# Expert and router weights laid out with consecutive rows per partition; their partner matrices read at a step of 8 or 4

## The diff under test

Partition p of a weight slot held rows p, 128 + p, 256 + p and so on: 8 runs of 2 KB for gate and up, 4 runs of 4 KB for down. Now it holds 8 (or 4) consecutive rows, one run of 16 KB. Chunk k then has the rows k, k + 8, k + 16, ... (or at a step of 4), so the matrix on the other side has to give the same columns: the transposes in `route` and the gather read `u2` at a step of 8 elements, and `hidden_T` reads `hh` at a step of 4. The router's weights are laid out in the same way. Matmul counts and shapes, bytes, slots and semaphores are as before. The weights of the mixer, of the modulation and of the pooling are not touched.

```diff
@@ -403,7 +403,10 @@
             w = {"g": w_gate, "u": w_up, "d": w_down}[kind]
             at = t * NE + e
             w = w[l, at] if isinstance(at, int) else w[l, bass.ds(at, 1)].rearrange("o a n -> (o a) n")
-            return w.rearrange("(k p) n -> p k n", p=P)
+            return w.rearrange("(p k) n -> p k n", p=P)
+
+        def spaced(a, step, at):
+            return a.rearrange("p (m k) -> p k m", k=step)[:, at, :]
 
@@ -783,7 +786,7 @@
                     for k in range(KC):
-                        last = tr(psum[2 * tt + k // 4][:, (k % 4) * P:(k % 4 + 1) * P], u2[:, tt, k * P:(k + 1) * P], ident)
+                        last = tr(psum[2 * tt + k // 4][:, (k % 4) * P:(k % 4 + 1) * P], spaced(u2[:, tt], KC, k), ident)
                     last.then_inc(s["u2T_ps"], 1)
@@ -818,7 +821,7 @@
                     for k in range(KC):
                         for tt in range(NT):
-                            last = mm(psum[2 + k // 4][:, (k % 4) * P:(k % 4) * P + CAP], u2[:, tt, k * P:(k + 1) * P],
+                            last = mm(psum[2 + k // 4][:, (k % 4) * P:(k % 4) * P + CAP], spaced(u2[:, tt], KC, k),
                                       Pg[:, tt, 0:CAP], start=tt == 0, stop=tt == NT - 1)
@@ -847,7 +850,7 @@
                     for cc in range(4):
-                        last = tr(psum[4][:, cc * P:cc * P + CAP], hh[0:CAP, cc * P:(cc + 1) * P],
+                        last = tr(psum[4][:, cc * P:cc * P + CAP], spaced(hh[0:CAP], 4, cc),
                                   cst[0:CAP, C_ID:C_ID + CAP])
@@ -1782,7 +1785,7 @@
-            pool.dma_start(wr, w_router.rearrange("(k p) e -> p k e", p=P)).then_inc(s_rt, 16)
+            pool.dma_start(wr, w_router.rearrange("(p k) e -> p k e", p=P)).then_inc(s_rt, 16)
```

## The computation

```python
def grouped_moe(u, w_router, b_router, w_gate, w_up, w_down):
    s = jax.nn.sigmoid(jnp.einsum('bld,de->ble', u, w_router))        # u: 256 x 1024
    ...                                                               # best group, best two experts in it -> gates
    for e in range(N_EXPERTS):
        h = jax.nn.silu(u @ w_gate[e]) * (u @ w_up[e])                # 1024 x 512 each
        y = y + gates[..., e:e + 1] * (h @ w_down[e])                 # 512 x 1024
    return y
```

## Baseline

| | |
|---|---|
| time, median of 3 runs | 1113.77 us (1109.98 to 1114.97) |
| profiled execution, span | 1110.3 us |
| PE busy | 1010.1 us (91%) |
| PEld busy | 768.3 us (69%) |
| DVE busy | 758.2 us (68%) |
| ACT busy | 589.2 us (53%) |
| chain that ended last | PE 80%, DVE 11%, DMA 3%, ACT 2% |
| DMA packets | 104628, 283.66 MB, of them 98432 of 2 KB to under 8 KB |
| transfers of w_gate, w_up, w_down | 32 of 2048 KB each; 9.5, 10.0, 9.4 us from issue to landing |

### Profiler output for the unedited kernel

One profiled execution on the slowest core, in us unless ns is written; L12 is line 12 of the kernel. 1 busy time (PEld: TensorE's weight loads), 2 busy tenths in 40 slices (PEclk: granted clock), 3 DMA queues, 4 the chain that ended last, 5 costly groups with the idle time before them and its releaser, 6 DMA issues.

```text
span 1110.3 us, 13081 instructions
## 1 busy us (share of the span) xinstructions
PE 1010.1 (91%) x4847; PEld 768.3 (69%) x4847; DVE 758.2 (68%) x948; ACT 589.2 (53%) x718; POOL 64.2 (6%) x83
## 2 busy tenths in 40 slices
PE   2899999989999879999999999768899999999992
PEld 0567765765566557888888888545788888888871
DVE  1523384771123557989989899547498998998984
ACT  2232251210235336877868777314387777786861
POOL 2100000003440100000000000020000000000000
PEclk9999999999889969999999999988899999999996
DMA  9967662555850497998989989704199899898931
GB/s 368 381 233 313 255 243 94 228 197 60 245 30 1 156 358 258 362 341 318 373 297 358 366 300 372 250 19 146 42 359 365 297 379 325 320 381 288 358 147 40
DMA packets 104628, 283.66 MB, mean 255 GB/s; under 512 B 3038, under 2 KB 4118, under 8 KB 98432
## 3 DMA queue, kind: packets, MB, share of 16 engines
q1 hardware_dynamic: 102256, 276.83, 67.6%
q0 software_dynamic: 2096, 5.59, 4.1%
q10 hardware_dynamic: 224, 0.56, 0.1%
HBM read 281.92 MB, written 1.05 MB: 255 GB/s over the span
## 4 chain that ended last, share of the span: by engine, by line
PE 80%; DVE 11%; DMA 3%; ACT 2%; issue 2%; DVEq 0%; ACTq 0%; POOLq 0%; POOL 0%; SPq 0%
PE bank L842 10%; PE bank L843 10%; PE bank L844 10%; PE bank L862 5%; PE bank L864 5%; PE bank L863 5%; PE bank L530 3%; DMA sb_ring<-in_w_mod 3%; PE bank L821 3%; PE bank L616 2%; PE bank L613 2%; PE bank L588 2%; PE bank L589 2%; PE bank L590 2%; PE bank L664 2%; DVE sb_split L1576 2%
## 5 line engine op out<-in xcount | busy, mean ns | idle before, releaser
L1576 DVE TENSOR_TENSOR sb_split<-sb_ring,sb_split 128x1024 fp32r<-128x1024 f32 x384 | 457.3, 1221 | 30.0 <-ACT sb_split L1145 10.7
L1145 ACT ACTIVATE sb_split<-sb_ring 128x1024 fp32r<-128x1024 f32 x384 | 406.6, 1063 | 122.7 <-PE bank L844 86.6
L842 PE MATMUL bank<-sb_split 128*128 128x512 f32 x512 | 203.9, 398 | 7.6 <-DVE sb_split L1598 5.1
L844 PE MATMUL bank<-sb_split 128*128 128x512 f32 x512 | 200.3, 391 | 0.0
L843 PE MATMUL bank<-sb_split 128*128 128x512 f32 x512 | 200.2, 391 | 0.0
L842 PEld LDWEIGHTS bank<-sb_split 128*128 128x128 f32 x512 | 96.5, 188 | 28.8 <-DVE sb_split L1598 5.4
L844 PEld LDWEIGHTS bank<-sb_split 128*128 128x128 f32 x512 | 96.6, 189 | 20.8
L843 PEld LDWEIGHTS bank<-sb_split 128*128 128x128 f32 x512 | 96.6, 189 | 19.0
L862 PE MATMUL bank<-sb_split 128*128 128x512 f32 x256 | 101.1, 395 | 5.1 <-DVE sb_split L1611 5.1
L863 PE MATMUL bank<-sb_split 128*128 128x512 f32 x256 | 100.3, 392 | 0.0
L864 PE MATMUL bank<-sb_split 128*128 128x512 f32 x256 | 100.3, 392 | 0.0
(11 more groups left out here) (242 smaller groups left out, 1265.0 us busy)
## 6 DMA issues: line engine op xcount, KB each, us to landing
sb_ring<-in_w_gate SPq DMA_DIRECT2D x32, 2048.0 KB, 9.5
sb_ring<-in_w_up SPq DMA_DIRECT2D x32, 2048.0 KB, 10.0
sb_ring<-in_w_down SPq DMA_DIRECT2D x32, 2048.0 KB, 9.4
sb_ring<-in_w_mod SPq DMA_DIRECT2D x24, 2048.0 KB, 12.1
sb_ring<-in_w_in SPq DMA_DIRECT2D x8, 2048.0 KB, 17.7
sb_ring<-in_w_out SPq DMA_DIRECT2D x2, 2048.0 KB, 12.4
sb_mixer_arena<-in_rpb POOLq DMA_DIRECT2D x32, 64.0 KB, 6.1
sb_h<-in_x SPq DMA_DIRECT2D x1, 1024.0 KB, 6.7
```

The costliest lines, as they stand in the source:

```text
L842: mm(bank, x_hi[:, k, :], hi, start=k == 0, stop=False)
L844: last = mm(bank, x_lo[:, k, :], hi, start=False, stop=k == KC - 1)
L1145: A(w_hi[q], slot(n)[:, q * PW:(q + 1) * PW], ACT.Copy).then_inc(sems["hi"], 1)
L1576: V.tensor_tensor(w_lo[q], slot(n)[:, q * PW:(q + 1) * PW], w_hi[q].bitcast(F32), ALU.subtract).then_inc(sems["lo"], 1)
```

## Expected

TensorE was taken to bound both expert stages, with weight transfers off the path. Strided reads by the gather and transposes were to add 0 to 3 us if nearly free, giving 1115 us, range 1108 to 1137.

## Timing with the edit

Change in run time: +3.0%.

The changed kernel takes 1147.13 us, median of 4 runs (1141.69 to 1150.13), against 1111.88 us for the kernel before (1109.71 to 1114.97, 4 runs). The ratio is 1.030, 95% interval 1.026 to 1.034: it is 3% slower (the two medians are 35.3 us apart). In the new file every line from 406 on stands three lines lower, so L821 is now L824 and L850 is L853.

What follows compares the result with a forecast made beforehand.

Steps and rivals of the forecast that it cites:

- TensorE bounds both stages, and the longer runs take nothing off the path: Expert stages: TensorE busy 276.14 of 280 us, no wait ended by a weight transfer, so longer transfers gain nothing.
- The gather's weight load of 0.192 us has slack under a step of 0.223 us: Gather: its weight load, 0.192 us at the median, already hides under each 0.223 us load-and-matmul step.
- The sum of 0 to 3 us: Whole kernel: time added by the strided reads of gather and transposes if such reads are nearly free.
- The milder case: 128 gather loads cost 0.05 us more each, 160 transposes 0.03 us each: 11 us, or 1%.
- The free read: Gather and transposes: TensorE's strided fp32 reads cost nothing, sum 0; held likelier than a cost.
- The case named for the slower side: Gather steps and transposes double: 46 us at most, half if part hides, 1137 us; chance 0.3 including milder forms.
- Its gather term: Gather at a step of 8: its steps double, adding 128 x 0.223 us at most.
- The term of the transposes: Hidden-matrix and router transposes: a strided read doubles their time, adding 160 x 0.11 us at most.
- the half-hidden case of 1137 us: Gather and transposes: half of the 46 us at most is added if part hides, giving 1137 us.

## Review

### Why the prediction was wrong: the gather had no slack for a read at a step

**Main cause.** TensorE takes longer to read `u2` at a step of 8 fp32 values. A gather of one expert group takes 7.60 us instead of 3.57. It lies on the path eight times, 28.0 us in all by the two traces. With that one step put into the kernel before, and the weights and the transposes as they were, the kernel took 1147.64 us, 1.029 of before (1.027 to 1.032), as much as the whole change (1147.13 us, 1.030). With the gather alone made plain again in the changed kernel it took 1120.1 us, 1.004 of before.

**TensorE bounds both stages, and the longer runs take nothing off the path.** Right. The transfers had ended no wait of the expert stage. With only the expert weights in runs of 16 KB the kernel took 1115.86 us, 1.001 of before (0.9985 to 1.004), with 34997 packets instead of 104628.

**The gather's weight load of 0.192 us has slack under a step of 0.223 us, so a slower read may cost nothing.** This step failed. In the kernel before, the row of a gather reads 3.57 us x32: 32 weight loads and 32 matmuls, for 16 `matmul` calls in the source. One pair takes 3.57 / 32 = 0.112 us, not 0.223. The 0.192 us is the time from start to end of one load, and it is longer than the 0.112 us from one load to the next: they overlap. From 630.80 to 634.30 us the loads were busy 3.50 of 3.50 us, and so were the matmuls. There was no slack for a slower read. At a step of 8 the load lasts 0.335 us and the pair takes 7.60 / 32 = 0.238 us. The sum of 0 to 3 us rested on this slack. The milder case, which counted one load per call and gave it 0.05 us more, was too small as well: per call it is 4.03 / 16 = 0.25 us.

**The free read is likelier, as the load has slack and four-byte data is taken slowly.** Wrong. There was no row of a read at a step to show it, and taken as it was, the plain fp32 gather left no room: its time doubled. The measured steady gathers are: plain 3.57 us, step 2 3.77 us, step 4 7.46 us, step 8 7.60 us. With the operands exchanged, so that `u2` streams at a step of 8, it takes 7.46 us.

**The case named for the slower side: a doubled gather and doubled transposes, 46 us at most, 1137 us if part hides.** The mechanism was the one that came, given a chance of 0.3 with its milder forms. Its gather term, 128 x 0.223 = 28.5 us, was met by 28.0, in part by luck: a steady gather more than doubled (4.03 us on 3.57), while the first of each layer, at a lower clock, grew by only 2.60 and 1.22 us. The term of the transposes, 160 x 0.11 = 17.6 us, was not. Four transposes at a step of 4 went from 0.44 to 0.47 us, 1 us over the 32 sets, and the 16 router transposes of layer 0, at a step of 8, went from 1.90 to 1.99 us. The transposes' loads did grow, but the time from one transpose to the next hardly did. The loads of the hidden matrix's transposes, before and after:

```profile
L850 PEld LDWEIGHTS bank<-sb_cst,sb_moe_arena x128: 138/139/141, 436.8 to 1076.4; 128*128 128x128 f32 x128
L853 PEld LDWEIGHTS bank<-sb_cst,sb_moe_arena x128: 197/204/212, 443.8 to 1113.1; 128*128 128x128 f32 x128
```

The range fell short: it ended at the half-hidden case of 1137 us, though nothing in the rows said that half would hide, and the time is 1147.13.

The Trainium skill, "SBUF — State Buffer", section "Door 1: The DMA port swizzle", gives 16-byte lines with full bandwidth if a line is hit at least twice, and so a free step of up to 4 fp32 values. The runs agree with the first half: a step of 2, two values from each 16 bytes, costs 0.20 us of 3.57. They disagree with the step of 4: 7.46 us. The measurement decides: at 4 there is one value in each 16 bytes, and the gather's read is slow. The prediction had the page's limit in view for a step of 8, and there the gather bore it out. The transposes, at steps of 4 and 8, paid almost nothing.

**What stays open.** Of about 33 us (0.030 x 1111.88; 35.3 between the medians) the gathers give 28 and the transposes 1. The rest lies outside them and, as far as the executions tell, goes with the granted clock. The four executions of the changed kernel took 1150.13, 1148.19, 1146.07 and 1141.69 us at mean clocks of 0.946, 0.947, 0.950 and 0.952. In the runs of the kernel before that stand beside the experiments, an execution at 0.947 took 1116.91 us, seven at 0.950 took 1115.14 to 1116.93 us, and one at 0.952 took 1111.81 us. At the same mean clock the two kernels are thus 29 to 31 us apart, close to the 29 us of the gathers and transposes. These are few executions, and the mean clock of a whole run is a coarse measure, so this points to the clock without showing it place by place.

One place where it shows: windows of the kernel before, then of the changed kernel, both behind the first gather:

```profile
417.30:424.00 6.70, 4.20 (x19) 3.44 (x19) 2.51 (x3) 3.21 (x4) 0.00 (x0) 1.00 0.84 313
424.00:430.00 6.00, 6.00 (x29) 4.95 (x28) 5.44 (x5) 4.90 (x6) 0.00 (x0) 1.00 0.07 15
```

```profile
421.50:424.00 2.50, 0.06 (x1) 0.00 (x0) 1.28 (x2) 1.08 (x2) 0.00 (x0) 0.83 0.99 419
424.00:426.00 2.00, 1.94 (x5) 1.56 (x6) 0.01 (x1) 0.00 (x0) 0.00 (x0) 0.50 0.43 180
...
430.00:436.00 6.00, 6.00 (x27) 4.94 (x27) 4.53 (x4) 4.86 (x6) 0.00 (x0) 1.00 0.00 0
```

TensorE is idle for about 2.5 us behind the gather in both. In the changed kernel the granted clock is then 0.50 (1.2 GHz) up to about 430 us; in the kernel before it stays at 1.00. The way from the first to the second gather (76.02 us instead of 70.53) is 2.8 us longer than the gather (2.60) and three sets of transposes (0.09) account for. But the changed kernel with a plain gather showed such a stretch too, from 419 to 422 us, so it isn't shown that the strided gather brings it about. Whether any part of the change lowers the mean clock is not shown either: with `u2` streamed at a step of 8 it was 0.957, above most runs of the kernel before. What it costs to have slower stretches between the two expert stages is not settled either. Nor is it why a transpose takes a strided read so much better than a matmul of the gather. The trace counts one load for each transpose and two for each fp32 matmul, and a load at a step of 8 takes 193 ns in the one and 335 in the other; what a load of each kind reads was not measured.

### What to carry to other kernels

A layout change that makes transfers longer is worth nothing where no wait ends with a transfer, and it moves its price to the matrix on the other side: look at the engine that reads that one. Keep the operands of an fp32 matmul consecutive, or at a step of 2 at most; here a step of 4 or 8 on the loaded operand doubled the gather, and so did a step of 8 on the streamed one, while transposes paid almost nothing. Before you call a load hidden, divide the stretch by the count of instructions in the trace, not by the calls in the source: a duration longer than the spacing means overlap, not slack.

### What the runs showed of the hardware

- The price of the gather jumps between steps of 2 and 4 fp32 values: 3.57, 3.77, 7.46 and 7.60 us for steps of 1, 2, 4 and 8. Doubling the step from 4 to 8 adds only 0.14 us. The steps of 2 and 4 are one run each, with six steady gathers that agree.
- A gather at a step of 8 takes nearly the same at a low clock: 7.90 us with a granted clock of 0.61 on average, 7.89 us at 0.78 and 7.60 us at 1.00. The plain one took 6.67 us at about 0.55 and 3.57 us at 1.00. The time of the strided one thus hardly depends on TensorE's clock.
- Either operand pays. With `u2` loaded at a step of 8 the load grows from 192 to 335 ns (and the matmul behind it from 275 to 402), and the gather takes 7.60 us. With `u2` streamed at that step the load stays at 208 ns, the matmul takes 412, and the gather 7.46 us.
- With the layout of the expert weights alone changed, a third of the packets (34997 for 104628, the bytes the same) moved neither the time of the kernel (1115.86 beside 1113.18 us, 1.001) nor its mean rate of 255 GB/s.
- A transpose read at a step of 4 lasts longer in its load (204 ns for 139), and yet four of them take 0.47 us for 0.44.
